# A decoder block on eight cores: the halves of the last stage swapped, and the diagonal's mask moved from VectorE to TensorE

## The diff under test

The mask of the diagonal tiles becomes a table of 0 and -30,000 in place of 1 and 0. TensorE adds it to the scores in PSUM, by a matmul with the identity, ahead of the exponential; the product on VectorE behind the exponential is dropped. The last stage takes half 0 first. The `v` of both halves goes through `vbuf`: half 0 is read back in four parts at tiles 2, 5, 8 and 11 of the second half's down product, half 1 after that product's end. The rstd of half 0 is formed at tile 8 of that down product, that of half 1 after the first tile of the last stage.

```diff
     accbuf = nc.dram_tensor("accbuf", [128, HT], F32, kind="Internal").ap()
-    vbuf = nc.dram_tensor("vbuf", [D, HT], BF16, kind="Internal").ap()
+    vbuf = nc.dram_tensor("vbuf", [D, S], BF16, kind="Internal").ap()
     xv = xT.rearrange("(kc p) s -> p kc s", p=128)
...
-        uG = at(0, [128, 16, HT], BF16)
-        u0p = at(100, [128, 16, HT], BF16)
+        uP = [at(o, [128, 16, HT], BF16) for o in (0, 100)]
         wpp = at(40, [128, 2, D], BF16)
...
-        order = [(nb * 4 + n2, hf) for nb in range(4) for hf in (1, 0) for n2 in range(4)]
+        order = [(nb * 4 + n2, hf) for nb in range(4) for hf in (0, 1) for n2 in range(4)]
...
-        s_sc, s_add, s_exp, s_mask, s_val = sem("s_sc"), sem("s_add"), sem("s_exp"), sem("s_mask"), sem("s_val")
+        s_sc, s_add, s_exp, s_val = sem("s_sc"), sem("s_add"), sem("s_exp"), sem("s_val")
...
                         w.wait_ge(d_aug[h % 2], 64 * (h // 2 + 1))
-                        pe.matmul(ps[b][:, 0:N], lhsT=dk[h % 2][m][:, j * 128:j * 128 + 128], rhs=dq[h % 2][m][:, q0:q0 + N],
-                                  start=True, stop=True).then_inc(s_sc, 1)
+                        mm = pe.matmul(ps[b][:, 0:N], lhsT=dk[h % 2][m][:, j * 128:j * 128 + 128], rhs=dq[h % 2][m][:, q0:q0 + N],
+                                       start=True, stop=j < 4 * c, skip_group_check=True)
+                        if j >= 4 * c:
+                            w.wait_ge(d_cb, 16)
+                            mm = pe.matmul(ps[b][:, 0:128], lhsT=ident, rhs=maskb, start=False, stop=True, skip_group_check=True)
+                        mm.then_inc(s_sc, 1)
                         free[b] = (s_exp, i + 1)
...
                             w.wait_ge(s_vones, 2 + 2 * (h // 2 + 1))
-                        if j >= 4 * c:
-                            w.wait_ge(s_mask, (h * 4 + c) * 8 + m * 4 + j - 4 * c + 1)
-                        else:
-                            w.wait_ge(s_exp, i + 1)
+                        w.wait_ge(s_exp, i + 1)
                         for q in range(jk, 4):
...
+            def v_sums(hf, b0):
+                for t in range(2):
+                    settle(b0 + t)
+                    pe.matmul(ps[b0 + t], lhsT=ones_f[:], rhs=r2[hf][:, t * 512:t * 512 + 512], start=True,
+                              stop=True).then_inc(s_rm, 1)
+                    free[b0 + t] = (s_rl, 2 * hf + t + 9)
+
             for hf in range(2):
...
                     bb = ((0, 1), (2, 3), (4, 5), (6, 7))[n % 4]
+                    if hf == 1 and n == 8:
+                        w.wait_ge(d_acc, 32)
+                        v_sums(0, 4)
                     settle(bb[0])
...
             for i, (n, hf) in enumerate(order):
-                u = uG if hf == 1 else u0p
+                u = uP[hf]
                 gb, eb = ((0, 1), (2, 3)) if i % 2 == 0 else ((4, 5), (6, 7))
...
                 for k in range(16):
-                    if hf == 1:
-                        w.wait_ge(s_v, 16 + k + 1)
-                    else:
-                        w.wait_ge(d_v, 64)
+                    w.wait_ge(d_v, 64 * (hf + 1))
                     for t in range(2):
...
                             free[gb[t]] = (s_sgs, 2 * i + t + 1)
-                if i == 0:
-                    w.wait_ge(s_eaccv, 2)
-                    w.wait_ge(d_acc, 32)
-                    for j in range(4):
-                        settle(4 + j)
-                        pe.matmul(ps[4 + j], lhsT=ones_f[:], rhs=r2[j // 2][:, j % 2 * 512:j % 2 * 512 + 512], start=True,
-                                  stop=True).then_inc(s_rm, 1)
-                        free[4 + j] = (s_rl, j + 9)
-                    w.wait_ge(d_pp, 32)
+                w.wait_ge(d_pp, 32)
                 settle(eb[0])
...
                     free[eb[t]] = (s_tt, 2 * i + t + 1)
+                if i == 0:
+                    w.wait_ge(s_eaccv, 2)
+                    v_sums(1, 6)
...
+            def v_rstd(hf, b0):
+                for t in range(2):
+                    r = r2[hf][:, t * 512:t * 512 + 512]
+                    w.wait_ge(s_rm, 2 * hf + t + 9)
+                    act.activation(out=r, in_=ps[b0 + t], func=AF.Ln, scale=1.0 / D, bias=EPS).then_inc(s_rl, 1)
+                    w.wait_ge(s_rl, 2 * hf + t + 9)
+                    act.activation(out=r, in_=r, func=AF.Exp, scale=-0.5).then_inc(s_rs, 1)
+
             for hf in range(2):
...
                     gc = cst[:, C_GPLE + n:C_GPLE + n + 1]
+                    if hf == 1 and n == 8:
+                        v_rstd(0, 4)
                     w.wait_ge(s_h1, 2 * di + 2)
-                    if hf == 0:
-                        w.wait_ge(d_us[n % 2], 16 * (n // 2))
-                        act.activation(out=us[n % 2], in_=h1[n % 3], func=AF.Copy, scale=gc).then_inc(s_v, 1)
-                    else:
-                        act.activation(out=uG[:, n, :], in_=h1[n % 3], func=AF.Copy, scale=gc).then_inc(s_v, 1)
+                    w.wait_ge(d_us[n % 2], 16 * (hf * 8 + n // 2))
+                    act.activation(out=us[n % 2], in_=h1[n % 3], func=AF.Copy, scale=gc).then_inc(s_v, 1)
                     if n == 0:
...
                         act.activation(out=sqE, in_=h1[n % 3], func=AF.Square).then_inc(s_esq, 1)
-            for j in range(4):
-                r = r2[j // 2][:, j % 2 * 512:j % 2 * 512 + 512]
-                w.wait_ge(s_rm, j + 9)
-                act.activation(out=r, in_=ps[4 + j], func=AF.Ln, scale=1.0 / D, bias=EPS).then_inc(s_rl, 1)
-                w.wait_ge(s_rl, j + 9)
-                act.activation(out=r, in_=r, func=AF.Exp, scale=-0.5).then_inc(s_rs, 1)
             for v in range(64):
+                if v == 2:
+                    v_rstd(1, 6)
                 w.wait_ge(s_sgs, v + 1)
...
                         nev += 1
-                    elif kind == 'score':
-                        i, h, c, m, j, b = p[1:]
-                        if j >= 4 * c:
-                            e = ebuf[i % 6][:, 0:128]
-                            w.wait_ge(d_cb, 16)
-                            w.wait_ge(s_exp, i + 1)
-                            dve.tensor_tensor(out=e, in0=e, in1=maskb, op=ALU.mult).then_inc(s_mask, 1)
                     elif kind == 'out':
...
+            def load_v(hf, gk):
+                for q in range(2):
+                    w.wait_ge(d_us[q], 128 * (hf + 1))
+                sp.dma_start(out=uP[hf][:, gk * 4:(gk + 1) * 4, :],
+                             in_=vbv[:, gk * 4:(gk + 1) * 4, hf * HT:(hf + 1) * HT]).then_inc(d_v, 16)
+
             for hf in range(2):
...
                         load_hr(1, 0)
-                    if hf == 0:
-                        w.wait_ge(s_v, n + 1)
-                        sp.dma_start(out=vbuf[n * 128:(n + 1) * 128, :], in_=us[n % 2]).then_inc(d_us[n % 2], 16)
+                    if hf == 1 and n in (2, 5, 8, 11):
+                        load_v(0, n // 3)
+                    w.wait_ge(s_v, di + 1)
+                    sp.dma_start(out=vbuf[n * 128:(n + 1) * 128, hf * HT:(hf + 1) * HT], in_=us[n % 2]).then_inc(d_us[n % 2], 16)
                     w.wait_ge(s_h1, 2 * di + 2)
...
             w.wait_ge(s_dn, 64)
-            for q in range(2):
-                w.wait_ge(d_us[q], 128)
             for gk in range(4):
-                sp.dma_start(out=u0p[:, gk * 4:(gk + 1) * 4, :], in_=vbv[:, gk * 4:(gk + 1) * 4, :]).then_inc(d_v, 16)
+                load_v(1, gk)
...
         aug[h, 1, 2] = -sl_d[h] * 128.0 * ((t // 128) % 4)
-    tb_c = np.concatenate([np.where(q - k >= 0, 1.0, 0.0), np.eye(128)], axis=1).astype(np.float32)
+    tb_c = np.concatenate([np.where(q - k >= 0, 0.0, NEG), np.eye(128)], axis=1).astype(np.float32)
     return (tb_swa.reshape(128, 4096), aug.reshape(48, S), tb_c)
```

## The computation

```python
# differential attention, one block of 128 queries
sc = jnp.einsum('bqhcd,bkhcd->bhcqk', qblk, k) * scale
sc = jnp.where(dist >= 0, sc - slopes[:, None, None, None] * dist, -jnp.inf)
pr = jax.nn.softmax(sc, axis=-1)
attn = pr[:, :, 0] - lam * pr[:, :, 1]
...
h = h + jnp.concatenate([ya, yd], axis=-1) @ w_out[i]
h = h + (jax.nn.silu(u2 @ w_gate[i]) * (u2 @ w_up[i])) @ w_down[i]
# last stage: per-layer input embedding
gate = jax.nn.sigmoid(rms_norm(h, g_ple[i]) @ w_ple_gate[i])
h = h + gate * rms_norm(p[i] @ w_ple_proj[i], g_ple_out[i])
```

## Baseline

| | us |
|---|---|
| time, median of 3 runs | 3665.64 |
| lowest and highest of the 3 | 3213.24, 3697.77 |
| the profiled execution's own time | 3208.72 |
| its span on the slowest core | 3206.2 |

### Profiler output for the unedited kernel

One profiled execution on the slowest core, in us unless ns is written; L12 is line 12 of the kernel. 1 busy time (PEld: TensorE's weight loads), 2 busy tenths in 40 slices (PEclk: granted clock), 3 DMA queues, 4 the chain that ended last, 5 costly groups with the idle time before them and its releaser, 6 DMA issues.

```text
span 3206.2 us, 49057 instructions; the slowest of 8 cores (3189.9 to 3206.2 us)
## 1 busy us (share of the span) xinstructions
PE 3028.9 (94%) x16529; PEld 1505.5 (47%) x16844; DVE 1570.2 (49%) x2631; ACT 1063.3 (33%) x1904; POOL 742.0 (23%) x660
## 2 busy tenths in 40 slices
PE   5888899999988999999999999999999999999998
PEld 2445555555545444444444444444444444444443
DVE  6777655555564114766666222156665640002454
ACT  4676666666665222122222111122222211112111
POOL 3512211111110331122222121122222221121333
PEclk9999999999999999999999999999999999999999
DMA  7321111110133778644454689744544447777763
GB/s 209 92 59 36 42 22 34 22 33 9 45 80 121 200 184 196 128 91 87 85 92 84 149 170 194 163 88 87 92 82 90 90 90 150 150 148 155 210 165 99
DMA packets 86370, 346.25 MB, mean 108 GB/s; under 512 B 9104, under 2 KB 17552, under 8 KB 70128
## 3 DMA queue, kind: packets, MB, share of 16 engines
q0 software_dynamic: 28768, 177.68, 32.4%
q1 hardware_dynamic: 57360, 165.42, 16.6%
HBM read 455.72 MB, written 64.49 MB: 162 GB/s over the span
## 4 chain that ended last, share of the span: by engine, by line
PE 83%; DVE 6%; issue 4%; ACT 3%; DMA 2%; SPq 1%; POOL 0%; DVEq 0%; ACTq 0%; another core or an unknown queue 0%; POOLq 0%
PE psall L786 31%; PE psall L828 18%; PE psall L734 7%; PE psall L600 7%; PE psall L848 6%; PE psall L684 3%; PE psall L666 3%; PE psall L766 3%; PE psall L620 2%; DMA arena<-xT 1%; DVE arena L1089 1%; PE psall L866 1%; DMA arena<-w_down 1%; ACT arena L937 1%; SPq L1676 1%
## 5 line engine op out<-in xcount | busy, mean ns | idle before, releaser
L786 PE MATMUL psall<-arena 128*128 128x512 bf16 x4500 | 988.1, 379 | 9.3 <-DVE arena L1244 4.5
L786 PEld LDWEIGHTS psall<-arena 128*128 128x128 bf16 x4592 | 449.6, 98 | 547.6 <-issue 7.1
L828 PE MATMUL psall<-arena 128*128 128x512 bf16 x2760 | 607.0, 380 | 6.8 <-DMA arena<-w_down 3.8
L600 PE MATMUL psall<-arena 128*128 128x512 bf16 x1534 | 460.3, 383 | 12.3 <-DVE arena L1089 8.6
L828 PEld LDWEIGHTS psall<-arena 128*128 128x128 bf16 x2816 | 275.9, 98 | 337.5 <-issue 6.6
L937 ACT ACTIVATE arena<-psall 128x512 bf16<-128x512 f32 (+3 forms) x640 | 316.0, 533 | 182.9 <-PE psall L666 142.4
L982 ACT ACTIVATE arena<-psall 128x512 f32<-128x512 f32 x246 | 146.9, 597 | 669.4 <-PE psall L786 665.8
L1333 DVE TENSOR_TENSOR arena<-psall,arena 128x512 f32<-128x512 f32 x64 | 41.2, 686 | 519.6 <-PE psall L828 519.6
L684 PE MATMUL psall<-arena 128*128 128x129 bf16 x2176 | 226.1, 221 | 25.6 <-DVE arena L1156 22.8
L1393 POOL TENSOR_TENSOR arena<-arena 128x512 bf16<-128x512 f32 x100 | 119.6, 1196 | 553.6 <-DVE arena L1096 386.5
L848 PE MATMUL psall<-arena 128*128 128x512 bf16 x1004 | 226.4, 381 | 6.5 <-DMA arena<-vbuf 5.5
(11 more groups left out here) (162 smaller groups left out, 3220.7 us busy)
## 6 DMA issues: line engine op xcount, KB each, us to landing
arena<-hbuf SPq DMA_DIRECT2D x96, 512.0 KB, 9.6
arena<-w_gate POOLq DMA_DIRECT2D x44, 1024.0 KB, 8.0
arena<-w_up POOLq DMA_DIRECT2D x44, 1024.0 KB, 8.0
arena<-w_down POOLq DMA_DIRECT2D x64, 704.0 KB, 8.4
hbuf<-arena SPq DMA_DIRECT2D x64, 512.0 KB, 8.4
arena<-w_in POOLq DMA_DIRECT2D x17, 1024.0 KB, 8.4
arena<-xT SPq DMA_DIRECT2D x16, 1024.0 KB, 10.1
arena<-xT SPq DMA_DIRECT2D x32, 512.0 KB, 6.8
```

The source lines that it names most:

```text
L600: mm = pe.matmul(ps[b], lhsT=wB[wi % 3][:, k, c0:c0 + 128], rhs=uT[:, k, tc * 512:tc * 512 + 512], start=k == 0, stop=k == 15)
L786: mm = pe.matmul(ps[bank], lhsT=weights[:, k0 + k, c0:c0 + 128], rhs=u[:, k, :], start=first and k == 0, stop=done and k == 7, skip_group_ ...
L828: mm = pe.matmul(ps[bb[t]], lhsT=wd[q % 3][:, f % 22, :], rhs=aT[:, f, t * 512:t * 512 + 512], start=f == 0, stop=f == NF - 1)
```

## Measured

The kernel now needs 0.74% less time.

The changed kernel took 3,185.99 us, median of four runs (3,184.46 to 3,193.04). The ratio to the kernel before is 0.9926, with a 95% interval of 0.9898 to 0.9954, so it is some 24 us faster. Executions in which one die ran at a lower granted clock, which lift the median of before (3,209.1 and 3,213.2 us without them), are left out of every ratio here, and where a trace shows such a die only the other die's cores are read.

A forecast was written before the change was run, and what follows sets the result against it. The prediction took TensorE to bound the kernel wherever the change acts. From 3,208.7 us it took 4 us off for differential attention and added 3 us for the last stage: about 3,207 us, range 3,192 to 3,224 us.

The forecast's parts named there:

- 3,208.7 - 4 + 3: Whole kernel: time before, 4 us off for differential attention (1 to 6 us faster), 3 us added for the last stage.
- these 22.8 us: Differential attention: value matmuls' 29 waits for VectorE's mask product; 15 to 20 us were expected to go.
- the 58 us that VectorE saves: Differential attention: VectorE drops 256 mask products of 225 ns; this saving was claimed to be mostly off the path.
- the prediction's first sentence: Wherever the change acts: TensorE bounds the kernel, so only its idle stretches and its own added work move the end.
- The price of the new matmuls: Differential attention: 256 more TensorE matmuls of 128 columns at 55 ns each cost 14 us, weight loads hidden.
- 0 to 6 us slower: Last stage: swapping the halves delays the read of stored tokens, partly exchanged with other loads; 3 us as the middle.
- the read waited for the last tile's store: Last stage: the late-read half must wait for its last tile's copy and store, some 8 us more.
- the 8.4 us: Last stage: time of the page's stores to hbuf, cited for the estimated delay until the last tile's store lands.
- the exchange within a full stretch of transfers: Start of last stage: DMA engines were full, so much of the read's delay is only an exchange with other loads.
- The eight megabytes more: Second down product: added stores and reads, 8 MB, should stay hidden behind its weights' prefetch.
- late down weights: Down product: strongest slower case, 8 MB delaying weights some 4 us in each of 16 tiles, ending near 3,275 us; slower 0.03.

## Review

### Why the prediction was wrong

The forecast was 3,207 us (its terms, 3,208.7 - 4 + 3, give 3,207.7), no change that matters, from 3,192 to 3,224 us. The kernel took 3,186 us. The main cause is VectorE's queue in differential attention: the mask's products stood in it behind the diagonal exponentials, everything behind them stood too, and TensorE waited for that. With only the products' waits put back into VectorE's order of the changed kernel, with no product and nobody waiting for it, the attention stretch grew from 608 to 625.7 us; with the waits and the products, from 608 to 631 us, against 633.4 us before the change.

- The step that failed: the prediction added up only the waits of TensorE that name the mask product, took 15 to 20 us of these 22.8 us as gone, and put "the 58 us that VectorE saves" as "mostly off the path", for which it gave no reason. With the mask left out on both engines the stretch was 598.3 us, so taking the product off VectorE was worth 35 us: 27 us of idle time of TensorE, from several lines, and 8 us inside what the profile counts as its busy time, which the prediction's first sentence (only TensorE's idle stretches and its added work move the end) had left out as well. By busy time VectorE had slack, 366 of 633 us on core 0, and busy time was the wrong measure. With the 256 products put back on VectorE without their waits, into a tile that nobody reads, the stretch took 609 us, at most 1 us more. What cost was the time in which VectorE was not busy and could not go on. The kernel before, on core 0, has this ahead of the mask product (L937 is the exponential; idle us, times):

```profile
  ACT arena L937: 128.4, 135
```

- That the wait of the value matmuls itself mattered is not refuted. With VectorE loaded and held as before, but TensorE free of the wait, the stretch took 630.8 us with the mask's matmuls in it; taking these at the 10 us by which they lengthen the changed kernel's stretch, the free wait alone is worth some 12 us, an estimate. The other 23 us are VectorE's queue, 17 of them with the waits alone.
- The price of the new matmuls, 14 us from 55 ns each, was right: 53 ns each in TensorE's busy time, 13.5 us in all, and 10 us in the length of the stretch, since they fill some of its idle time.
- The last stage, put at 0 to 6 us slower and 3 us in the middle, came out about even: 1 us shorter, with 1.7 us of sums moved into the down product. With the halves swapped alone, and the mask left on VectorE, the time was 1.0016 times that of before (0.9995 to 1.0037). As the prediction said, the read waited for the last tile's store, and the DMA engines were full there (0.99 to 1.00 busy before, from 2,934 to 2,975 us). That store took 19.6 us to land on the slowest core, not the 8.4 us that the prediction took from the stores to another buffer; yet the read itself then took 19 us from its issue instead of 38 us, presumably because the other loads had gone ahead of it, which no run shows. It ended 41 us after the down product instead of 40 us, each on the slowest core of its trace. TensorE's wait for it was 3.3 us in the mean of the cores before and 3.8 us after. The sizes were off; the exchange within a full stretch of transfers was seen.
- The eight megabytes more under the second down product stayed hidden, as forecast, and late down weights, which would have cost some 4 us in each of 16 tiles, did not come: that product is 1.7 us longer on every core, as long as the two sums moved into it take.

The sum that the runs give: 25 us less in attention (35 less for the product off VectorE, 10 more for the matmuls), 1.7 us more in the down product, 1 us less in the last stage, and 3 us more in the gate and up products and the first down product, whose cause stays open. That makes 21 us in the mean of the cores of the two traces; the time of the slowest core, over the runs compared, fell by some 24 us (15 to 33).

The Trainium skill's page "PSUM — Partial Sum Buffer", section "Engine vs sequencer instructions", says that the queues of ScalarE, VectorE and GpSimd are strict FIFO. The traces agree: 256 waits put into VectorE's order, without any work, held two lines that do not need these exponentials, a projection's end and the scaling of an output tile, for 46.1 and 19.6 us on one core.

### What to carry to other kernels

An instruction that waits on another engine costs an in-order engine more than its own duration: count the idle time ahead of it, ask what stands behind it, and ask who waits for that. A releaser row names only the last link; when an instruction leaves such a queue, the lines that never named it get faster as well. A small mask is cheap as one more accumulating matmul (53 ns for 128 columns here) where the scores are in PSUM anyway, and it takes a hop between engines out of the chain.

### What the runs showed of the hardware

- On VectorE, waits without work cost more than work without waits: 256 waits for an exponential made the attention stretch 17 us longer, 256 products of 128x128 at most 1 us.
- Part of a matmul stall shows as busy time: the same matmuls in the same order took 582.5 us of busy time with 106 recorded stops, and 574.8 us with 70.
- A 256 KB store took 19.6 us to land on the slowest core of the changed kernel, while the DMA engines were 0.89 busy. The longest store to that buffer took 13.9 to 20.9 us on the eight cores, against medians of 7.0 to 8.8 us.
